# Two-layer decoder step: inputs laid out by channel, layer one's attentions placed between projection pieces, layer two's memory products placed ahead of the out projection and the ConvFFN

### Which function is being tuned?

```python
def mem_kv(mem, g_norm, w_kv, k_norm):          # per layer: mem 256 x 1024, w_kv 1024 x 1024
    kv = rmsnorm(mem, g_norm) @ w_kv
    mk = rmsnorm(kv[..., :MEM_WIDTH].reshape(B, N, MEM_HEADS, MEM_HEAD_DIM), k_norm)
    mv = kv[..., MEM_WIDTH:].reshape(B, N, MEM_HEADS, MEM_HEAD_DIM)
    return mk, mv

def mem_attend(mq, mk, mv):
    s = jnp.einsum('blhd,bmhd->bhlm', mq, mk) * (MEM_HEAD_DIM ** -0.5)
    return jnp.einsum('bhlm,bmhd->blhd', jax.nn.softmax(s, axis=-1), mv)

def layer_tail(x, tok, mq, mk, mv, q_norm, w_o, g_ffn, conv_prev, w_up, conv_w, conv_b, w_down):
    mqn = rmsnorm(mq.reshape(B, L, MEM_HEADS, MEM_HEAD_DIM), q_norm)
    m_out = mem_attend(mqn, mk, mv).reshape(B, L, MEM_WIDTH)
    x = x + jnp.concatenate([tok, m_out], axis=-1) @ w_o
    y, conv_new = conv_ffn(rmsnorm(x, g_ffn), conv_prev, w_up, conv_w, conv_b, w_down)
    return x + y, conv_new

for i in range(DEPTH):                          # layer 0: GLA, layer 1: stick-breaking
    h = rmsnorm(x, norm_mix[i])
    tok, mq, S = gla_mixer(h @ w_in_gla[j], ...)        # q, k, v, g, gate, mq; chunks of 64 tokens
    mk, mv = mem_kv(mem_prompt, mem_norm[i], w_mem_kv[i], mem_k_norm[i])
    x, c = layer_tail(x, tok, mq, mk, mv, ...)
```

### Which lines change?

The host now hands over x, the memory tokens and all small vectors by channel, so the transposes of them go, and with them those of the convolution's rows (now stored by channel). The rms factor of x and of the memory tokens no longer multiplies the operand ahead of the products: it is applied to the results as they leave PSUM. TensorE starts with the memory products of layer one alone; the in projection follows, its query pieces first. The memory attention's scores, transposes and values are set inside and behind in-projection pieces 11 to 15, and the GLA steps inside and behind the value panels and the four gate pieces. The memory keys of layer two stand between the last gate piece and the out projection, the memory values of layer two between the out projection and the first ConvFFN piece; the store of them in DRAM goes. Slots 2 and 3 of the weight ring hold the high and low parts of the memory tokens during the first 20 panels, which therefore use two slots. GpSimd's masks of the GLA attention become a multiplication on VectorE. The low parts of the first 4 panels are made on VectorE. The diff, cut to its core (from the order of panels, TensorE's blocks, then the other engines):

```diff
-MEM0, IN0, V0, OUT0 = 0, 4, 10, 12
+IN0, OUT0 = 4, 14
 CHUNKS = ((0, 8, 16), (8, 8, 28), (16, 6, 40))
-GIN = (0, 256, 1552, 1808, 1024, 1280)
 GV = 512
-VP = 6
+FRONT = ([("m", 0, 0, 0), ("m", 0, 0, 1), ("m", 0, 1, 0), ("m", 0, 1, 1)] + [("i", c) for c in (1552, 1808, 0, 256)] + [("V", 0), ("V", 1)]
+         + [("i", c) for c in (1024, 1280)] + [("m", 1, 0, 0), ("m", 1, 0, 1)] + [("o", c) for c in range(4)] + [("m", 1, 1, 0), ("m", 1, 1, 1)])
...
-SLOT_OF = [g % SLOTS if g < OUT1 else TURN[(g - OUT1) % len(TURN)] for g in range(NPANELS)]
+SLOT_OF = [g % 2 if g < len(FRONT) else g % SLOTS if g < OUT1 else TURN[(g - OUT1) % len(TURN)] for g in range(NPANELS)]
...
+    return PANEL_OF[n] < 4 or PANEL_OF[n] > L0
...
+        mem_hi, mem_lo = (wringr[:, s].rearrange("p (k m) -> p k m", k=KD) for s in (2, 3))
...
+        def k_half(g, q):
+
+            return 1 - q if OUT0 <= g < OUT0 + 4 else q
...
-            def after_memory_piece():
-                p = cursor.pos
-                if 1 <= p < 5:
-                    x_unit(2 * p - 2)
-                    x_unit(2 * p - 1)
-                if p == 5:
-                    pe.wait_ge(row2_in, 64)
-                    tr_unit(B4, "cv2", [(NCC * l, rows2[l]) for l in range(2)])
-                if p in (5, 7):
-                    l = p // 2 - 2
-                    pe.wait_ge(prev_in, 32)
-                    tr_unit(B6, ("prev", l), [(2 * NB * f, prows[l][:, P * f:P * f + P]) for f in range(NF)])
-                if p == 6:
-                    pe.wait_ge(diag_ok, 1)
-                    B4.put(pe, "rx")
-                    for t in range(TT):
-                        last = mm(PS[:, 4, P * t:P * t + P], ones[:, :], sq[:, 0, P * t:P * t + P], start=True, stop=True)
-                    last.then_inc(B4.full, 1)
-                    pe.wait_ge(s_sq, 1)
-                    B6.put(pe, "ms0")
-                    mm(PS[:, 6, 0:NB], ones[:, :], sq8, start=True, stop=True).then_inc(B6.full, 1)
-                if p == 8:
-                    mem_keys(1, (B4, B6))
-                cursor.pos += 1
-
-            def mem_kv(l):
-                for half in range(2):
-                    for b in (2 * half, 2 * half + 1):
-                        if l == 0:
-                            pe.wait_ge(dense_free[b], 1)
-                    tiles = [(2 * half + t, P * t, P) for t in range(MT)]
...
-            def mem_prompt():
-                pe.wait_ge(o_out, 4)
-                pe.wait_ge(dense_free[0], 9)
-
-                def scores(h):
-                    pe.wait_ge(mq_ok, h + 1)
-                    if h >= 2:
-                        pe.wait_ge(pe_ok, h - 1)
-                    for t in range(TT):
-                        last = mm(PS[:, 2 * (h % 2) + t // 2, 256 * (t % 2):256 * (t % 2) + 256],
-                                  zT[:, 8 + h, P * t:P * t + P], memKT[:, h, :], start=True, stop=True)
-                    last.then_inc(sc_done, 1)
-
-                def transposes(a):
-                    pe.wait_ge(pn_ok, a + 1)
-                    for mt, B in ((0, B5), (1, B7)):
-                        tr_unit(B, ("pT", a, mt), [(P * t, pb0[a % 2][:, t, P * mt:P * mt + P]) for t in range(TT)])
-
-                def values(a):
-                    B5.read(pe, ("pT", a, 0))
-                    B7.read(pe, ("pT", a, 1))
-                    PO[a].put(pe, ("po", a))
-                    for mt in range(MT):
-                        last = mm(PS[:, PO[a].b, :], memV[:, mt, P * a:P * a + P], pT0[a % 2][:, mt, :],
-                                  start=(mt == 0), stop=(mt == MT - 1))
-                    last.then_inc(PO[a].full, 1)
-
-                def gla_norm(h):
-                    norm_sums(("gla", h), [GN[h]], 1, cuts(PROMPT))
-
-
-                scores(0)
-                scores(1)
-                next(sample_steps)
-                gla_norm(0)
-                gla_norm(1)
-                scores(2)
-                pe.wait_ge(pairc_free, 4)
-                transposes(0)
-                transposes(1)
-                scores(3)
-                values(0)
-                gla_norm(2)
-                transposes(2)
-                gla_norm(3)
-                next(sample_steps)
-                values(1)
-                transposes(3)
-                values(2)
-                values(3)
-
-            def out_projection():
-
-                def ready(k):
-                    if k == 0:
-
-                        pe.wait_ge(pe_ok, 4)
-                        pe.wait_ge(xlo_ok, 1)
...
+            def mem_piece(p, k0, memory, banks, after_quarter=None):
+
+                tiles = [(banks[t], P * t, P) for t in range(MT)]
+                token_panel(4 * p, tiles, (mem_hi, mem_lo), k0, k0 == 0, k0 == 4, lambda k: pe.wait_ge(memlo_ok, KD * memory + k + 1), after_quarter)
...
+            def attention(j):
+
+                pe.wait_ge(qk_ok, 1)
+                for c, B in ((0, B4), (1, B5)):
+                    B.put(pe, ("att", 2 * j + c))
+                for t in range(TT):
+                    for c, B in ((0, B4), (1, B5)):
+                        r = 64 * c
+                        last = mm(PS[:, B.b, P * t:P * t + P], zT[r:r + 64, 2 + j, P * t:P * t + P],
                                   zT[r:r + 64, j, P * t:P * t + P], start=True, stop=True)
-                    last.then_inc(att_done, 1)
-
-                def updates(n):
...
+            def outputs(j):
+
+                for c, B in ((0, B4), (1, B5)):
+                    B.read(pe, ("att", 2 * j + c))
+                if j == 0:
                     pe.wait_ge(st_ok, 1)
-                    outputs(0)
-                    outputs(1)
-                elif n == 6:
-                    outputs(2)
-                    outputs(3)
+                else:
+                    pe.wait_ge(o_out, 2)
+
+                def within(t, c):
+                    h = 2 * j + c
+                    return mm(PS[:, 2 + c, P * t:P * t + P], vT[:, t, P * h:P * h + P], att[:, h, t, :], start=(t == 0), stop=(t == TT - 1))
+
+                within(0, 0)
+                within(0, 1)
+                for n in range(1, NCH):
+                    for c in range(2):
+                        r = 64 * c
+                        mm(PS[:, 2 + c, CH * n:CH * n + CH], S[r:r + 64, n - 1, j, :], zT[r:r + 64, j, CH * n:CH * n + CH],
+                           start=False, stop=False)
+                for t in range(1, TT):
+                    for c in range(2):
+                        last = within(t, c)
...
+                def midway(gi):
+                    if gi == 9:
+                        in_norm()
+                    if gi == 10:
+                        query_sums(0)
+                    if 12 <= gi < 16:
+                        mem_transposes(gi - 12)
+                    if 11 <= gi < 15:
+                        mem_scores(gi - 11)
+
+                def after(gi):
+                    if gi == 10:
+                        query_sums(1)
+                        mem_keys(0)
+                    if gi in (11, 12):
+                        query_sums(gi - 9)
+                    if gi >= 12:
+                        mem_values(gi - 12)
+
+                for gi in range(8, 16):
+                    b = in_banks(gi)[0]
+                    pe.wait_ge(dense_free[b], 1 + (gi - 8) // 2)
+                    if gi < 10:
+                        pe.wait_ge(dense_free[b + 1], 1)
+                    fm_piece(2 * gi, in_banks(gi), (hh, hl), h_split(0) if gi == 8 else None, lambda: midway(gi))
+                    after(gi)
+                gate_down()
+
+            def gla_values():
+
+                def after_quarter(v):
+                    if v == 0:
...
+                def midway(gi):
+                    if gi == 20:
+                        updates(0)
+                        sample_value()
+                    if gi == 21:
+                        sample_state()
+                    if gi == 22:
+                        outputs(1)
+                        sums4("s_os", 2, sq_o)
+                    if gi == 23:
+                        gla_sums(1)
+
+                def after(gi):
+                    if gi == 20:
+                        updates(4)
+                        sample_probs(0)
+                    if gi == 21:
+                        outputs(0)
+                        sample_values(0)
+                    if gi == 22:
+                        gla_sums(0)
+                    if gi == 23:
+                        gla_sums(2)
+
...
+            def memory_keys_next():
+                pe.wait_ge(o_out, 4)
+                mem_piece(12, 0, 1, (2, 3), lambda h: gla_sums(3) if h == 0 else None)
+                mem_piece(13, 4, 1, (2, 3))
...
+                for i in range(KD):
+                    pe.wait_ge(dense_free[ffn_bank(i)], ffn_uses("out", i) - 1)
+                    if i == 1:
+                        pe.wait_ge(dense_free[3], 3)
```

(159 more changed lines are left out.)

1328 lines of the change are left out of this document (634 added, 694 removed).

### Where does the old version spend its time?

One profiled execution on the slowest core, in us unless ns is written; L12 is line 12 of the kernel. 1 busy time (PEld: TensorE's weight loads), 2 busy tenths in 40 slices (PEclk: granted clock), 3 DMA queues, 4 the chain that ended last, 5 costly groups with the idle time before them and its releaser, 6 DMA issues.

```text
span 960.6 us, 15074 instructions; the slowest of 8 cores (943.9 to 960.6 us)
## 1 busy us (share of the span) xinstructions
PE 906.6 (94%) x6439; PEld 754.3 (79%) x6439; DVE 343.3 (36%) x597; ACT 341.1 (36%) x629; POOL 332.8 (35%) x281
## 2 busy tenths in 40 slices
PE   3988999999899899999999999999997799889998
PEld 3877868898599899999999999999993777333332
DVE  4584033222833632221122211122652986213330
ACT  4754244344723544432343332344531233111110
POOL 3857334222034354444444444444530111100000
PEclk9999999977999899999999999999998899699999
DMA  8875511220112433323332333322426864999992
GB/s 262 236 188 167 142 44 46 77 65 11 34 45 88 132 101 103 97 89 94 91 88 89 88 89 89 88 67 67 134 89 192 276 219 139 311 306 319 307 333 75
DMA packets 85682, 131.54 MB, mean 137 GB/s; under 512 B 4818, under 2 KB 54123, under 8 KB 83292
## 3 DMA queue, kind: packets, MB, share of 16 engines
q1 hardware_dynamic: 82784, 113.58, 39.5%
q0 software_dynamic: 2832, 17.00, 5.4%
HBM read 126.56 MB, written 4.03 MB: 136 GB/s over the span
## 4 chain that ended last, share of the span: by engine, by line
PE 88%; DVE 7%; ACT 2%; DMA 1%; issue 1%; SPq 0%; POOL 0%; DVEq 0%; ACTq 0%
PE PS L559 52%; PE PS L596 9%; PE PS L953 8%; PE PS L962 4%; PE PS L583 3%; PE PS L516 2%; DVE scr L1786 1%; PE PS L1130 1%; PE PS L764 1%; DMA wring<-w_in_sb 1%; PE PS L1077 1%; PE PS L880 1%; PE PS L761 1%; DVE xT L2164 1%; DVE prod L2163 1%
## 5 line engine op out<-in xcount | busy, mean ns | idle before, releaser
L2420 POOL TENSOR_TENSOR parts_r<-wring,parts_r 128x512 fp32r<-128x512 f32 (+1 forms) x220 | 294.7, 1344 | 387.7 <-ACT parts_r L1299 387.4
L559 PE MATMUL PS<-hh_r,parts_r 128*128 128x258 f32 x2048 | 383.6, 287 | 6.5 <-DVE parts_r L1772 5.3
L559 PEld LDWEIGHTS PS<-hh_r,parts_r 128*128 128x128 f32 x2048 | 325.2, 193 | 10.3 <-issue 7.1
L559 PE MATMUL PS<-hl_r,parts_r 128*128 128x258 f32 x1024 | 273.3, 287 | 0.0
L1299 ACT ACTIVATE parts_r<-wring 128x512 fp32r<-128x512 f32 (+1 forms) x232 | 142.8, 623 | 359.1 <-PE PS L559 298.4
L559 PEld LDWEIGHTS PS<-hl_r,parts_r 128*128 128x128 f32 x1024 | 197.6, 193 | 0.1
L559 PE MATMUL PS<-E_r,parts_r 128*128 128x258 f32 x1056 | 130.5, 285 | 0.0
L559 PEld LDWEIGHTS PS<-E_r,parts_r 128*128 128x128 f32 x1056 | 129.1, 192 | 0.1
L2080 DVE TENSOR_TENSOR xT<-xT,PS 128x516 f32<-128x516 f32 x32 | 22.1, 692 | 116.4 <-PE PS L559 116.4
L596 PE MATMUL PS<-parts_r,E_r 128*128 128x512 f32 x160 | 49.6, 430 | 8.5 <-POOL parts_r L2420 5.7
L596 PE MATMUL PS<-parts_r,hh_r 128*128 128x512 f32 (+1 forms) x160 | 54.1, 412 | 1.6 <-DVE scr L2175 1.0
(11 more groups left out here) (414 smaller groups left out, 1007.9 us busy)
## 6 DMA issues: line engine op xcount, KB each, us to landing
wring<-w_ffn_up SPq DMA_DIRECT2D x26, 1024.0 KB, 7.1
wring<-w_ffn_down SPq DMA_DIRECT2D x12, 1024.0 KB, 7.0
wring<-w_mem_kv SPq DMA_DIRECT2D x8, 1024.0 KB, 11.9
wring<-w_in_gla SPq DMA_DIRECT2D x8, 1024.0 KB, 7.1
wring<-w_out SPq DMA_DIRECT2D x8, 1024.0 KB, 7.7
wring<-w_in_sb SPq DMA_DIRECT2D x8, 1024.0 KB, 6.6
E<-w_ffn_up SPq DMA_DIRECT2D x5, 1024.0 KB, 17.0
chunk<-w_ffn_up SPq DMA_DIRECT2D x4, 1024.0 KB, 16.8
```

The lines of the kernel that those rows point to most:

```text
L559: last = mm(PS[:, banks[c], 0:w], part(n, a, 512)[:, P * k:P * k + P], x[:, kk, o:o + w], start=(q == 0 and k == 0 and a == 0 and x is src ...
L2420: gp.tensor_tensor(part_as(n, 1, src, w), src, part_as(n, 0, src, w), ALU.subtract).then_inc(wlo_ok, 1)
```

### How fast was the old version?

| | before |
|---|---|
| median of 3 runs | 961.56 us (955.24 to 964.8) |
| profiled execution, its time | 962.31 us |
| profiled execution, span of the slowest core (core 7) | 960.6 us |
| spans of the eight cores | 943.9 to 960.6 us |
| TensorE busy in matmuls | 906.6 us, 94% of the span |
| chain that ended last, share of TensorE | 88% |
| VectorE, ScalarE, GpSimd busy | 36%, 36%, 35% |
| mean granted TensorE clock, die 0 and die 1 | 0.970 and 0.957 of full speed |
| moved by DMA | 131.54 MB, mean 137 GB/s |

### Did it help?

Change in run time: -3.6%.

The changed kernel takes 926.25 us (median of 10 runs), the kernel before 961.94 us in the same set. The ratio is 0.9637, 95% interval 0.9606 to 0.9667: faster by 3.6%, about 35 us. A few disturbed runs (up to 1,017 us) are left out of the ratio and of the times given for the experiments. The profiled execution took 926.48 us, its slowest core 924.7 us.

What follows compares the result with a forecast made beforehand. The prediction took TensorE to bound the kernel. Savings of 11 + 14 + 7 + 6 + 2 = 40 us, less 4 us for waits, gave a forecast of 925 us, range 905 to 942 us.

Steps and rivals of the forecast that it cites:

- the start: Ahead of the in projection: 11 us saved by an earlier first memory product, 14 us by transposes, slow clock and waits.
- the memory attention: Its work stays, placed between pieces: 7 us saved, with the last norm and split hidden behind layer two's keys.
- TensorE bounds the kernel: Whole kernel: TensorE busy 94% of the span, 88% of the chain of waits; only shortening its sequence or filling holes counts.
- Norm ahead of the ConvFFN: Stretch with 4.15 us idle and a clock of 0.86 in 24 us: layer two's values placed there save 6 us.
- Transposes of the convolution's rows: Convolution: 22 transposes no longer needed, at 0.87 us for eight, save 2.4 us.
- The rival: Two slots for 20 panels: panels wait for slots, then land; 60 us lost against 40 won, 981 us; slower 0.04.
- The 4 us given back for new waits: Taken off the summed saving of 40 us for waits in the two-slot ring and on VectorE.

### Why the prediction came out right, and where its steps missed

The forecast was 925 us in a range of 905 to 942 us; measured were 926.25 us against 961.94 us. The total held in part by luck: two of its terms were too large, the start by 8.5 us and the memory attention by some 6, a part of about 14 us that it did not see was missing from it, and these cancelled.

**The main cause.** The 35 us have three parts, each measured in the changed kernel by undoing it or by trying its counterpart. The order of the GLA output products is one: before, each head took one 128-row product and then two 64-row ones, over and over; now all fourteen 64-row products of two heads stand in one group, the two halves of the rows in turn. The other two are layer two's memory products, moved from the start to places where TensorE would wait, and the shorter start. The figures are the delay at the end of the first two ConvFFN pieces, medians over the cores against 295.5 us of the changed kernel.

| part | run | worth |
|---|---|---|
| order of the GLA output products | old order put back | 15.0 us |
| layer two's memory products out of the start, into places where TensorE would wait | 96 more products in the start cost 15.0 us; two thirds fewer at the new places save 1.2 us | about 13 us |
| the start: earlier first product, no transposes, low parts on VectorE | all three put back | 8.4 us |

15.0 + 13.2 + 8.4 = 36.6 us; the traces put 33.2 us between the kernel before (330.3 us) and the changed kernel at that point (297.1 us), and 34.8 us against its second trace (295.5 us). The middle figure is 15.0 less 1.8 (1.2 us for two thirds of the products, scaled to all); the move itself was not undone. The parts were measured one at a time, so that they add up is a check, not a proof. The first two are about equal: taken core by core in its own stretch, the old order costs 13.7 us, and with the changed kernel's order that stretch takes 143.6 or 143.7 us in every kernel run.

Told by stretches instead, the 34.9 us between the medians at the first product of layer two (704.3 and 669.4 us) are 16.5 up to the second in-projection piece, 14.1 from there to the out projection, 1.3 lost in the out projection, 4.0 up to the first two ConvFFN pieces and 1.7 in the rest of layer one, to a tenth. Layer two takes the same in both.

**TensorE bounds the kernel: held.** It was 94% busy before and 95% after. But the rule that follows from it, to count what shortens TensorE's sequence, needs a second look at each place: 7.9 us of transposes put back into the start cost 0.9 us at the end of the second in-projection piece and 2.0 us at the end of the first two ConvFFN pieces, and 14.9 us of memory products left out before the out projection and the ConvFFN saved 1.2 us.

**The start, 11 us for an earlier first product and 14 for transposes, slow clock and waits, 25 together: the sum held at the point that it was made for, and no further.** The in projection begins 48.0 us earlier, 25.7 us after 22.3 us for the products that were put off. The first product comes at 11.0 us, not at 9, so that some 9 us came from it and some 17 from the rest. But two pieces later the net lead is 16.5 us. The step that failed is that time won ahead of the in projection stays won: behind its begin TensorE waits for VectorE, which makes x's low parts and the sum of its squares. The waits of TensorE in the changed kernel's first 75 us (us in total, times, longest):

```profile
PE PS L586 <- DVE parts_r L1759: 12.0, 3, 11.0
PE PS L524 <- DVE prod L2121: 3.1, 1, 3.1
PE PS L504 <- DVE E L1848: 2.3, 1, 2.3
PE PS L547 <- DVE hl_r L1865: 1.4, 2, 0.7
```

The first row is mostly the 11.0 us until the first product. The second and fourth lie inside the first two in-projection pieces, the third behind them, at 67 us. They are about half of the 9.2 us between 25.7 and 16.5: on the slowest core TensorE is idle for 4.7 us from 38.5 to 59.0. The other half is work: it is busy for 15.8 us there, against 11.8 us for the same two pieces before, since the products that sum x's squares (3.3 us) now stand inside them, and the granted clock is 0.92 instead of 1.00. With 72 transposes put back into the start, the delay at the in projection's begin was 5.2 us and at the end of its second piece 0.9 us. With the late first product, the transposes and GpSimd's low parts put back together it was 10.9 us and 6.5 us.

**Layer one's memory attention placed between pieces, 7 us for holes filled: not found.** From the second in-projection piece to the out projection the kernel took 165.5 us before and 162.6 us after; less 11.2 us of layer two's keys that now stand there, the gain is 14.1 us. The old order of the GLA outputs, put back alone, made the same stretch 13.2 us longer (core by core). So placing the attention between the pieces gave 1 us at the most. Its own stretch of before had left TensorE idle for some 4 of 30 us, but its TensorE work had also stood beside the last norm and split of the GLA; now the keys have to cover them, and do so with a rest of waits. From the last gate piece to the out projection are 19.2 us (202.3 to 221.5) for 11.2 us of key products and some 2 us of norm sums. Near its end the chain goes from VectorE's sample output to ScalarE and only then to the weight splits that stand behind it in ScalarE's order:

```profile
217.49 0.17 DVE mixS L2102
...
217.82 0.62 ACT parts_r L1273
218.44 0.07 issue
218.51 1.70 POOL parts_r L2456
220.21 0.14 issue
220.34 2.66 PE PS L586 x6
```

ScalarE had split nothing of the weights since 213.5 us, and TensorE stood for 2.4 us. That this wait could be had back by another order on ScalarE was not tried.

**Norm ahead of the ConvFFN filled with layer two's value products, 6 us: 4.0 us.** From the end of the out projection to the end of the first two ConvFFN pieces: 20.4 us before, 27.6 us after with 11.2 us of value products in it, so 16.4. The out projection itself became 1.3 us longer (46.7 to 48.0), 0.9 us of which are the transposes of layer two's keys that now stand in it.

**Transposes of the convolution's rows, 2.4 us: about right.** From there to layer two 374.0 us became 372.3 (371.6 when the changed kernel was run again, and in both when taken core by core).

**The rival, a two-slot weight ring that shows its landings: not seen beyond the start.** The small products of the first 38 us do wait for landings (10.9 and 9.4 us of the chain are transfers), as the prediction had allowed for by the bytes that must land. From 72 to 120 us TensorE is busy for 48.0 of 48 us on two slots. The 4 us given back for new waits were too few: 25.7 became 16.5 in the first pieces alone, 9.2 us, and the 7 us counted for the attention did not come either.

**What was missing.** The diff changed the order of 64-row and 128-row products, and the prediction read it as attention work that stays as it is. The trace of before had the sign: a clock of 0.76 and 0.65 in the two stretches, 0.69 in the projection pieces between them, without one idle gap. Put back alone, the old order took 10.4 and 8.8 us for two pairs of heads instead of 3.7 and 3.7, slowed the next products (the sample's, 3.57 us for what takes 1.84) and cost 15.0 us in all. TensorE's timeline of before shows the price of the order and then the clock's fall on the same rows (two records are one product):

```profile
198.84 0.49 PE L761 MATMUL PS<-scr,E 128*128 128x128 f32 x2
199.26 0.66 PE L764 MATMUL PS<-E,scr 64*128 64x64 f32 x4
...
204.71 1.11 PE L764 MATMUL PS<-E,scr 64*128 64x64 f32 x4
205.76 0.79 PE L761 MATMUL PS<-scr,E 128*128 128x128 f32 x2
```

The pair of 64-row products needs 0.66 us at first and 1.11 us five microseconds on. The granted clock there is 1.00 up to 203.05 us and 0.52 from 203.05 to 207.5 us, which are the two levels of 2.4 and 1.2 GHz. At the higher one a 128-row product with its two 64-row products takes 1.00 us (198.84 to 199.84), so two heads would take some 7.4 us, against 3.7 grouped. By this estimate about half of the 15 us is the order's own price and the other half the clock's. Grouping by itself, with the heads still one after the other, gets back all but 2 to 3 us; the clock then stayed at 1.00 on four of the eight cores and fell once, behind a group, on the other four. With the halves of the rows in turn it stayed at 1.00 through both groups on all eight. The Trainium skill, TensorEngine Tiling (Array Packing), section Key Properties, states that changing the tiling mode, not just the tile, drains TensorE; the traces agree: a 128-row product took 0.42 us, to the start of the next, when 64-row ones stood on both sides, and 0.27 us in a row (12 records, 6 products, in 1.60 us). The remaining 2 to 3 us are for taking the halves of the rows in turn: 14 products in 1.78 us against 2.94. The Trainium skill, TensorE: Matmul & The Clock Gate, section Part 3: Packing small matmuls, says that a weight load overlaps running matmuls only when its row group differs; the two durations agree with that. Why the granted clock falls with the mixed order was not isolated: that it does was seen on every core of two kernels, before and with the old order put back. The old order also writes one head's products into one PSUM bank after another product of that head, where the grouped 128-row products change bank each time; that was not tried apart.

### What carries over to other kernels?

Read the granted clock beside the busy share: a stretch at 0.65 to 0.8 with no idle time in it is worth a look at what kinds of products are mixed there, and small products of one row count go together, with the row halves in turn. When work is taken out of a start, follow the lead past the next two or three waits before it is added to the sum; here 25.7 us became 16.5. Work that must be done somewhere is nearly free where a norm or a split makes TensorE wait, but it fills only as much as the wait is long, and a wait that other work used to cover has to be counted when that work moves.

### What did the hardware show that was not expected?

VectorE and GpSimd slow each other down when both read SBUF. The same low part of x (128x516) took VectorE 0.75 us while GpSimd was idle (until 36.7 us) and 1.5 to 1.8 us each for the four that ran beside four low parts of GpSimd, which themselves took 1.5 to 1.75 us each instead of 1.29. The two behind them, once GpSimd had ended at 43.3 us, took 0.74 us again (the row of six below holds all of these). VectorE's timeline after, then GpSimd's:

```profile
35.06 0.75 DVE L1865 SCALAR_TENSOR_TENSOR hl_r<-xT,cv,hh_r 128x516 fp32r<-128x516 f32 x1
...
37.27 7.96 DVE L1865 SCALAR_TENSOR_TENSOR hl_r<-xT,cv,hh_r 128x516 fp32r<-128x516 f32 x6 [0.18 <-ACT hh_r L1357]
```

```profile
36.70 6.64 POOL L2456 TENSOR_TENSOR parts_r<-wring,parts_r 128x512 fp32r<-128x512 f32 x4 [32.02 <-ACT parts_r L1273]
45.49 1.29 POOL L2456 TENSOR_TENSOR parts_r<-wring,parts_r 128x512 fp32r<-128x512 f32 x1 [2.16 <-ACT parts_r L1273]
```

The Trainium skill, SBUF — State Buffer, section Who interferes with whom, states that a VectorE instruction with two SBUF inputs contends with a GpSimd instruction that reads SBUF; both of these do, and the durations agree.

The four took VectorE 6.9 us instead of some 3.0. This falls on the very stretch in which the start's lead is lost, from 38 us on. No run took it away, so its share of the 9.2 us that are lost there is open.
